# Token transposes of the RWKV recurrence moved ahead of a gate block, with taps and modulation steps dealt anew

## What was changed

The halves of `tok_a` are transposed directly behind the first run of short matmuls of level 2 (`level(2)`), ahead of `gate_p` block 4, where they stood behind `level_up(2)`, between blocks 4 and 5. The halves of `tok_v` are transposed directly behind `level(3)`, ahead of block 6, where they stood between blocks 6 and 7. ScalarE's order, and the table of the banks, follow. Of the 18 taps left for the levels, VectorE does 5, 7 and 6 behind steps 0, 1 and 2 instead of 4, 8 and 6; in layer 1 it does 3 and 2 modulation steps behind steps 0 and 1 instead of 2 and 3, and GpSimd's DMA issues follow the same table.

```diff
--- before.py
+++ after.py
@@ -43,8 +43,8 @@
 ADA_PC, ADA_Z = (8, 8), (0, 2, 4, 6)
 ADA_OUT = 9
 ADA_WO = (2, 2, 2, 2, 2, 2, 0, 0)
-BACK_TAPS = (4, 8, 6, 0, 0, 0)
-BACK_ADA = ((3, 4, 4, 3, 3, 3), (2, 3, 3, 3, 3, 2))
+BACK_TAPS = (5, 7, 6, 0, 0, 0)
+BACK_ADA = ((3, 4, 4, 3, 3, 3), (3, 2, 3, 3, 3, 2))
 DECAY = float(np.exp(-0.5))
 PAD_P, PAD_C = 16, CONV_K - 1
 MIX_FILLS = 16
@@ -286,9 +286,9 @@
             run = lambda name, first, n: [(l, name, b) for b in range(first, first + n)]
             order = run("pc", 0, 6) + run("z", 0, NB_RKV + 1 + l) + run("gate_r", 0, 2)
             order += run("vres", 0, 4 * l) + run("a", 0, 4) + run("g", 0, 4) + run("gate_r", 2, 2)
-            order += run("gate_p", 0, 5) + run("tok_a", 0, 2)
-            order += run("gate_p", 5, 2) + run("tok_v", 0, 2)
-            order += run("gate_p", 7, 1) + run("akv", 0, 2) + run("mean_c", 0, 1)
+            order += run("gate_p", 0, 4) + run("tok_a", 0, 2)
+            order += run("gate_p", 4, 2) + run("tok_v", 0, 2)
+            order += run("gate_p", 6, 2) + run("akv", 0, 2) + run("mean_c", 0, 1)
             order += run("gate_r", 4, 1) + run("mod", 0, 1) + run("gate_r", 5, 1) + run("var_c", 0, 1)
             order += run("gate_r", 6, 1) + run("mod", 1, 1) + run("gate_r", 7, 1)
             order += run("gate_c", 0, KC)
@@ -811,12 +811,12 @@
                 gate(l, "gate_p", 2)
                 gate(l, "gate_p", 3)
                 level(l, 2)
+                tokens(l, "tok_a", kk_a)
                 gate(l, "gate_p", 4)
-                tokens(l, "tok_a", kk_a)
                 gate(l, "gate_p", 5)
                 level(l, 3)
+                tokens(l, "tok_v", vv)
                 gate(l, "gate_p", 6)
-                tokens(l, "tok_v", vv)
                 gate(l, "gate_p", 7)
                 for g in range(2):
                     evac((l, "akv", g), akv[:, 512 * g:512 * g + 512], n=512)
@@ -2006,14 +2006,14 @@
                 level_up(1)
                 gate(l, "gate_p", 3)
                 level(2)
+                token_rows("tok_a", at_)
                 gate(l, "gate_p", 4)
                 level_up(2)
-                token_rows("tok_a", at_)
                 gate(l, "gate_p", 5)
                 level(3)
+                token_rows("tok_v", vt_)
                 gate(l, "gate_p", 6)
                 level_up(3)
-                token_rows("tok_v", vt_)
                 gate(l, "gate_p", 7)
                 pe.wait_ge(za_done, ACT_DONE[l, "tok_v", 1])
                 for g in range(2):
```

## The program it belongs to

```python
def _ada(x, c, w, b, g):
    mod = jax.nn.silu(c) @ w + b
    shift, scale, gate = jnp.split(mod, 3, axis=-1)
    h = _rms(x, g) * (1 + scale[:, None, :]) + shift[:, None, :]
    return h, gate[:, None, :]

def _wkv7_scan(r, w, k, v, kk, a):
    def step(state, inp):
        r_t, w_t, k_t, v_t, kk_t, a_t = inp
        sa = jnp.einsum('bhij,bhj->bhi', state, -kk_t)
        state = (state * w_t[:, :, None, :]
                 + sa[..., None] * (kk_t * a_t)[:, :, None, :]
                 + v_t[..., None] * k_t[:, :, None, :])
        return state, jnp.einsum('bhij,bhj->bhi', state, r_t)
    ...

    # the convolution of the conv branch, 31 taps over 256 channels
    u = lax.conv_general_dilated(u, conv_w[:, None, :].astype(u.dtype), (1,), ((CONV_K - 1, 0),),
                                 dimension_numbers=('NWC', 'WIO', 'NWC'),
                                 feature_group_count=CONV_W) + conv_b
    ...
    # the merge of the three branches
    g_p, g_c, g_r = jnp.split(jax.nn.sigmoid(z[..., OFF_GATE:OFF_VRES]), N_BRANCH, axis=-1)
    merged = g_p * y_pool + g_c * y_conv + g_r * y_rwkv
```

## The kernel as it stood

| what | value |
|---|---|
| median of three runs | 1913.88 us (1907.04 to 1914.73) |
| the profiled execution | 1909.53 us, span 1907.6 us |
| TensorE busy over the span | 1841.7 us (97%) |
| VectorE busy over the span | 1450.9 us (76%) |
| chain that ended last | PE 87%, DVE 8%, ACT 2%, issue 2%, DMA 1% |
| levels 1 to 5 of layer 0 | about 158 to 234 us from the start |
| levels 1 to 5 of layer 1 | about 675 to 762 us from the start |
| granted clock, 690.4 to 700.8 us | 1.00 |
| granted clock, 700.8 to 713.6 us | 0.73 |
| granted clock, 724.0 to 734.3 us | 0.83 |

### Its profile

The page is one execution under the profiler, slowest core; times in us unless marked ns, Lnnn a source line. Parts: engine busy times, 40 slices in busy tenths (PEclk is TensorE's granted clock), DMA queues, the critical chain, the costliest instruction groups (busy, mean ns, idle before and its releaser), DMA issues.

```text
span 1907.6 us, 29358 instructions
## 1 busy us (share of the span) xinstructions
PE 1841.7 (97%) x11563; PEld 1519.1 (80%) x11563; DVE 1450.9 (76%) x1380; ACT 960.1 (50%) x845; POOL 102.8 (5%) x148
## 2 busy tenths in 40 slices
PE   7999999999999989997999999999999999999998
PEld 4878888788878678886888888888888888878886
DVE  5767667655545676455999999999999999989997
ACT  2131211444421312113777777777777777667775
POOL 0402211000011011000000000000000000000000
PEclk9999999999999999998999999999999999999999
DMA  9824467755264333233999998999989999889993
GB/s 379 276 96 160 159 217 241 261 191 177 87 234 142 111 123 134 91 132 123 336 372 369 368 369 305 365 365 373 368 304 355 375 369 373 306 324 367 369 370 142
DMA packets 220746, 504.59 MB, mean 265 GB/s; under 512 B 9904, under 2 KB 36784, under 8 KB 220544
## 3 DMA queue, kind: packets, MB, share of 16 engines
q1 hardware_dynamic: 208480, 460.65, 66.5%
q0 software_dynamic: 12192, 42.86, 6.6%
HBM read 502.43 MB, written 1.05 MB: 264 GB/s over the span
## 4 chain that ended last, share of the span: by engine, by line
PE 87%; DVE 8%; ACT 2%; issue 2%; DMA 1%; SPq 0%; DVEq 0%; ACTq 0%
PE ps L1707 26%; PE ps L2133 19%; PE ps L2135 19%; PE ps L2134 19%; DVE wide L1039 2%; DVE conv_y L1206 2%; PE ps L2339 1%; PE ps L2149 1%; DMA scr<-in_ada_w 1%; DVE w_lo L1421 1%; DVE scr L1017 1%; ACT w_hi L854 1%; DMA wide<-in_ada_w 0%; PE ps L2165 0%; PE ps L1987 0%
## 5 line engine op out<-in xcount | busy, mean ns | idle before, releaser
L1421 DVE TENSOR_TENSOR w_lo<-ring,w_hi 128x2048 fp32r<-128x2048 f32 x369 | 839.8, 2289 | 150.0 <-ACT w_hi L854 148.0
L854 ACT ACTIVATE w_hi<-ring 128x2048 fp32r<-128x2048 f32 x369 | 707.4, 1919 | 314.6 <-PE ps L2135 314.4
L2133 PE MATMUL ps<-w_hi,f_hi 128*128 128x512 f32 x1072 | 424.8, 396 | 13.7 <-issue 6.8
L2135 PE MATMUL ps<-w_hi,f_lo 128*128 128x512 f32 x1072 | 419.5, 391 | 0.0
L2134 PE MATMUL ps<-w_lo,f_hi 128*128 128x512 f32 x1072 | 419.0, 391 | 0.0
L1707 PE MATMUL ps<-h,ring 128*128 128x256 f32 x1392 | 324.4, 391 | 1.0 <-ACT h L708 0.7
L1707 PEld LDWEIGHTS ps<-h,ring 128*128 128x128 f32 x1392 | 268.0, 195 | 48.1 <-issue 8.2
L2133 PEld LDWEIGHTS ps<-w_hi,f_hi 128*128 128x128 f32 x1072 | 202.1, 188 | 58.3 <-issue 15.0
L2135 PEld LDWEIGHTS ps<-w_hi,f_lo 128*128 128x128 f32 x1072 | 202.0, 188 | 43.7
L2134 PEld LDWEIGHTS ps<-w_lo,f_hi 128*128 128x128 f32 x1072 | 202.5, 189 | 41.2
L2133 PE MATMUL ps<-w_hi,act_hi 128*128 128x512 f32 x536 | 216.0, 403 | 2.4 <-DVE w_lo L1421 1.5
(11 more groups left out here) (304 smaller groups left out, 1476.0 us busy)
## 6 DMA issues: line engine op xcount, KB each, us to landing
ring<-in_moe_w SPq DMA_DIRECT2D x336, 1024.0 KB, 7.1
ring<-in_w_in SPq DMA_DIRECT2D x20, 2048.0 KB, 9.7
wide<-in_ada_w POOLq DMA_DIRECT2D x80, 512.0 KB, 4.9
ring<-in_ffn_w SPq DMA_DIRECT2D x66, 512.0 KB, 4.5
ring<-in_w_o SPq DMA_DIRECT2D x4, 2048.0 KB, 11.2
scr<-in_ada_w SPq DMA_DIRECT2D x4, 1024.0 KB, 10.7
ring<-in_rwkv_proj SPq DMA_DIRECT2D x2, 2048.0 KB, 9.7
scr<-in_ada_w SPq DMA_DIRECT2D x4, 512.0 KB, 14.5
```

The source lines that it names most:

```text
L854: act.activation(w_hi[:, slot % N_SPLIT, :], pieces[:, slot, :], ACT.Identity).then_inc(hi_ready, 1)
L1421: dve.tensor_tensor(w_lo[:, slot % N_SPLIT, :], pieces[:, slot, :], w_hi[:, slot % N_SPLIT, :].bitcast(f32), ALU.subtract).then_inc(split_ ...
L2133: pe.matmul(dst, lh, rh, start=first, stop=False, skip_group_check=True)
L2135: return pe.matmul(dst, ll, rh, start=False, stop=last, skip_group_check=True)
```

## Measured

The edit saved 0.86% of the run time.

| | median | range | runs |
|---|---|---|---|
| before, beside it | 1912.12 us | 1907.04 to 1914.73 | 4 |
| after | 1895.05 us | 1894.36 to 1896.44 | 4 |

The ratio is 0.9914, with a 95% interval of 0.9894 to 0.9934: the kernel is 17.1 us faster by the medians, 12.6 to 20.3 us by the interval. The profiled execution after took 1896.44 us, span 1894.5 us.

The account below looks back on a forecast made before the run. The prediction took TensorE to set the pace of both recurrences. Waits of 13.0 us, slower gate products of 3.6 and slower transposes of 1.3 sum to 17.9 us; less a microsecond or so for new waits, 1896.5 us, range 1889 to 1905.

Parts of the forecast that it names:

- The main cause: Second token transpose of each pair, both layers: four TensorE waits for a late-read PSUM bank, 13.0 us together, would go.
- The clock behind the waits: Behind the transpose waits: a lower granted clock slows gate products, 3.6 us, and second transposes, 1.3 us; both would go.
- The new short waits: A microsecond or so was left for new short TensorE waits, as the margin at level 3 was thin.
- The margin at level 3: Layer 1: TensorE reaches level 3's short matmuls at about 707 us, VectorE finishes level 2 sums at about 706.5 us.
- The taps moved ahead of level 1: VectorE, ahead of level 1: the two moved taps would fall into its idle time.
- The way to no gain: Short matmuls: late level 2 and 3 sums make TensorE wait there, stalls only move, about 1911 us; chance of same 0.10.
- The rest follows TensorE: Rest of the program: it follows TensorE, so the gain of about 18 us should reach the end.
- The time itself: Whole kernel: 1896.5 us predicted, range 1889 to 1905; chances faster 0.88, same 0.10, slower 0.02.

Follow-up runs that it names:

- second comparison: The changed kernel as it is, measured again against the kernel before, on one chip with the new order and old deal: 1896.26 us beside 1910.19 us, ratio 0.9924.

## Looking back

### Why the prediction was right, and which of its terms missed

The forecast was 1896.5 us, with a gain of 17.9 us before new waits; measured are 1895.05 us, 17.1 us below the kernel before, and 13.9 us between the medians of a second comparison (1896.26 us beside 1910.19).

- **The main cause: the second token transpose of each pair waited for a PSUM bank that VectorE read late, behind its convolution taps.** It was said that four waits, 13.0 us together, would go. They went, all four. That is what made the kernel faster. With the new order alone and the old deal of taps the levels 2 and 3 of both layers took 15.1 us less, and the whole change takes 16.8 us less. With the transposes left where they were and only VectorE's reads of the two banks moved into the middle of its taps, they took 14.9 us less. With the new deal alone the waits stayed, 9.5 us instead of 13.0, and those levels took only 2.3 us less.
- **The clock behind the waits.** It was said that the gate products behind the waits, of 5.07, 4.90 and 4.78 us instead of 3.72, and the slower second transposes came from a lower granted clock and would cost 4.9 us. That was right, and it was shown by itself: with the waits kept and filled with matmuls of zeros the gate product behind the longest took 3.62 us, the granted clock around it was 1.00 instead of 0.73, and levels 2 and 3 of both layers took 5.1 us less. So of the 16.8 us, 13.0 are the waits and about 5 the clock, less 1.2 us of new waits. The Trainium skill, "TensorE: Matmul & The Clock Gate", "What's actually happening", has the clock pass at half or full rate by how busy TensorE has lately been; the filled waits agree, with 1.00 where the empty ones had 0.73.
- **The new short waits.** A microsecond or so was left for them, and they came to 1.2 us. That the size fits is luck, as their place was wrong. They were expected at the short matmuls of level 3, for VectorE's sums; they are at the gate block behind each pair of transposes, which waits 0.34 or 0.25 us for ScalarE's copy of the first half. In the turn of the banks that half stands two blocks ahead of it, in both kernels. Before, the stall between the two halves left ScalarE the time: in layer 1 the half was begun 6.9 us ahead of the gate block, and now 1.4 us. The same short wait, of 0.25 us, came in layer 0 when the stall was taken away with the transposes in their old place.
- **The margin at level 3.** This step missed by the most. The margin was put at 0.5 us: TensorE there at 707 us by the old time scale, and VectorE's level 2 sums finished at 706.5. On these terms nothing was left, as VectorE finishes all the sums at 704.29 us of the trace after, just when TensorE starts level 3. Two tap operations of 0.69 us were to go, but 0.69 us was a mean over 16 operations, 15 of them at about 0.49 us and one of 3.2 us, so the two are worth 1.0 us and not 1.4; the modulation step fewer is worth 1.4 us and not 1.28. What saved it was not in the prediction: TensorE needs only the first half of the sums to begin, and has it 1.2 us ahead, and the second half 1.0 us ahead. That no wait came is in part luck. The deal of taps and steps does matter there: with the old deal TensorE waits 1.30 us at that point, and on one chip the whole change was 1.5 us faster than the order alone by the medians, with intervals that overlap.
- **The taps moved ahead of level 1.** They were to fall into VectorE's idle time, and did: in layer 1 VectorE was idle for 1.87 and 1.12 us between those taps and its level 1 sums, and is idle for 0.54 us in the changed kernel, and TensorE got no wait for VectorE there.
- **The way to no gain**, sums so late that the stalls only change their place, did not come about: with the new order and the old deal, which makes them latest, the wait at level 3 was 1.3 us, in one layer only.
- **The rest follows TensorE.** That was right to within 4 us. The gain by time is 17.1 us in the first comparison and 13.9 in the second, against 16.8 in levels 2 and 3 of both layers by the trace; in the profiled executions it is 13.1 us. In those, 1.8 us were lost ahead of the changed part of layer 0, mostly at a lower clock (0.74 instead of 0.83 from 110 to 130 us), and 1.4 us at a lower clock at the start of layer 0's feed-forward part, behind a wait of 2.55 us that both kernels have. Six of the eight profiled kernels lost the 1.4 us there and two did not, the kernel before and the one with the filled waits. Whether the earlier arrival brings that about, or chance, stays open; no run separates it from the kernel's own scatter of 1905.65 to 1915.00 us.
- **The time itself** fits in part by luck. The forecast started from a kernel before of 1913.88 us, the median of three runs; in 30 later runs its median was 1909.7 us. From there the same sum would have given about 1892 us, below the 1895.05 and 1896.26 us measured.

### What to carry to other kernels

Where two buffers are used in turn by blocks with different readers, ask of every block who must read the one two ahead of it, and what that reader has in its queue first: a small block behind a slow reader stalls the whole engine. Either give the small block the place behind a block that was read long ago, or have the slow reader serve the buffer in the middle of its long work; here each took 15 us off levels 2 and 3 of both layers, of which 9 to 13 us showed in the time of the whole kernel. Price a TensorE wait with the slower matmuls behind it, and look at the longest single operation of a group before using its mean.

### What the runs showed of the hardware that was not expected

**A shorter wait can cost more behind it.** With the new deal alone the longest wait shrank from 5.36 to 2.93 us, and from the start of the second half of the transposes to the end of the gate block it took 6.90 us, where it had taken 5.82. Behind a wait of 2.07 us instead of 3.11 it took 5.64 us, where it had taken 5.52, and behind the wait of 1.50 us in layer 0 only 3.94 us, as behind the waits filled with matmuls of zeros. So cutting 3.5 us of waits gained 2.3 us. What a wait costs in clock was not in proportion to its length.

**One tap operation takes 3.2 us instead of 0.485.** The instances of the tap line in the kernel before (duration ns, min/median/max), and the windows of that line alone around it, in layer 1:

```profile
L1206 DVE SCALAR_TENSOR_TENSOR conv_y<-conv_a,par,conv_y x120: 477/485/3205, 67.4 to 726.8; 128x256 f32<-128x256 f32 x120
```

```profile
696.30:698.70 2.40, 2.40 (x1) 1.00 1.06 414
698.70:706.40 7.70, 7.13 (x15) 0.84 0.34 131
```

That tap, and GpSimd at that time:

```profile
695.84 3.21 DVE L1206 SCALAR_TENSOR_TENSOR conv_y<-conv_a,par,conv_y 128x256 f32<-128x256 f32 x1
```

```profile
696.25 2.50 POOL L635 TENSOR_TENSOR scr<-scr,cst 128x512 f32<-128x512 f32 x2
```

A single tap fills the 2.4 us in which GpSimd makes its two level masks. The Trainium skill, "SBUF — State Buffer", "SBUF: two separate sides", has a VectorE instruction with two SBUF inputs and a GpSimd instruction that reads SBUF share a pair of ports under an exclusive lock, so that one blocks the other. The trace agrees that one is held, for 3.2 us less 0.485, that is 2.7 us, beside 2.50 us of GpSimd. By that section the one that starts first has the ports for its whole instruction; here the tap starts 0.41 us before the first mask and is still the one held, until 0.3 us behind the second, and the measurement decides. The kernel before has three such taps (at 154.02, 695.84 and 719.03 us), each with the same 0.41 us; two others, at 676.99 and 678.40 us, take 1.4 us each with one mask beside them. These 2.7 us are a part of the taps of 11.01 us that stood ahead of the wait of 5.36 us. In the changed kernel it is the same (max 3211 ns). That moving the masks would help was not tried.
